# S5 output products moved from a block's last chunk to the head of the next block

## What was changed

A tile's output products leave chunk 15 of their own block and stand at the head of the next block, straight in front of the next tile's input products; the eighth tile's stand at the head of the first V block. They write bank 3 of `main` (`s5_y`) and not `side`. So they wait until the turned rows of the block before have been copied out of that bank (`t_free`), and the turn in chunk 1, which writes bank 3, waits for the add of the source (`side_free`). The input products no longer wait for `side_free`, the first tile's aside. VectorE's add moves from chunk 15 to chunk 0 of the next block, behind the low part of chunk 3. ScalarE's Gelu moves from the front of the first V block to its chunk 2. The first tile is taken out of the loops of TensorE and VectorE.

```diff
+        s5_y = main[:, 3, 0:T]
...
-        C_AT = CH - 1
...
+            def s5_inputs(i):
+
+                if isinstance(i, int):
+                    pe.wait_ge(side_free, 1)
+                pe.wait_ge(su_ready, i + 1)
+                pe.wait_ge(bt_in, i * 64 + 64)
+                for r in range(2):
+                    for j in range(SJ):
+                        rows = slice(32 * j, 32 * j + 32)
+                        mm = pe.matmul(side[:, j, r * T:(r + 1) * T], s5_bt[rows, r, :],
+                                       s5_u[rows, :], start=True, stop=True)
+                        if r == 1:
+                            mm.then_inc(s5_bmm, 1)
+
+            def s5_outputs(i):
+
+                pe.wait_ge(s5_cprime, i + 1)
+                pe.wait_ge(s5_done, i * SJ + SJ)
+                for r in range(2):
+                    for j in range(SJ):
+                        mm = pe.matmul(s5_y[32 * j:32 * j + 32, :], s5_cp[:, j, r, :],
+                                       s5_h[j][:, r * T:(r + 1) * T], start=(r == 0), stop=(r == 1))
+                mm.then_inc(s5_cmm, 1)
+
+            def s5_block(i):
 
                 for c in range(CH):
                     if c == 0:
-                        s5_inputs()
-                    if c == C_AT:
-                        s5_outputs()
+                        if not isinstance(i, int):
+                            pe.wait_ge(t_free, i + B_QK - 1)
+                            s5_outputs(i - 1)
+                        s5_inputs(i)
                     if c == T_AT:
+                        pe.wait_ge(side_free, i + 1)
                         turn_rows(i + (B_QK - 1), i + (B_QK - 1))
                     chunk_in(i + B_QK, c)
 
+            s5_block(0)
+            with pe.Fori(1, B_V - B_QK) as i:
+                s5_block(i)
...
             def v_block(i):
 
                 for c in range(CH):
+                    if c == 0 and isinstance(i, int) and i == 0:
+                        pe.wait_ge(t_free, B_V - 1)
+                        s5_outputs(FT - 1)
                     if c == T_AT and isinstance(i, int) and i == 0:
+                        pe.wait_ge(side_free, FT + 1)
                         turn_rows(B_V - 1, B_V - 1)
...
-            act.wait_ge(side_free, FT + 1)
-            act.activation(br[:, SSM0:SSM0 + FT, :], br[:, SSM0:SSM0 + FT, :],
-                           ACT.Gelu_apprx_tanh).then_inc(gelu_done, 1)
...
+                    if c == 2 and isinstance(i, int) and i == 0:
+                        act.wait_ge(side_free, FT + 1)
+                        act.activation(br[:, SSM0:SSM0 + FT, :], br[:, SSM0:SSM0 + FT, :],
+                                       ACT.Gelu_apprx_tanh).then_inc(gelu_done, 1)
...
+            def add_source(f):
+
+                dve.wait_ge(s5_cmm, f + 1)
+                y = br[:, SSM0 + f, :] if isinstance(f, int) else br[:, bass.ds(f + SSM0, 1), :].rearrange(
+                    "p f t -> p (f t)")
+                dve.scalar_tensor_tensor(y, y, pars[:, bass.ds(f + PC["ssm_d"][0], 1)], s5_y,
+                                         ALU.mult, ALU.add).then_inc(side_free, 1)
+
             def s5_block(i):
 
                 for c in range(CH):
                     low(i + B_QK, c + LEAD)
+                    if c == 0 and not (isinstance(i, int) and i == 0):
+                        add_source(i - 1)
...
-                    if c == C_AT:
-                        dve.wait_ge(s5_cmm, i + 1)
-                        y = br[:, SSM0 + i, :]
-                        dve.scalar_tensor_tensor(y, y, pars[:, bass.ds(i + PC["ssm_d"][0], 1)], side[:, 0, 0:T],
-                                                 ALU.mult, ALU.add).then_inc(side_free, 1)
```

More of the change, by code:

```diff
@@ L1179, in s5_block @@
                             dve.tensor_tensor(hs, s5_m1, s5_m2, ALU.subtract).then_inc(s5_done, 1)
-                    if c == 3 * SJ - 1 and not isinstance(i, int):
+                    if c == 3 * SJ - 1 and not (isinstance(i, int) and i > 0):
                         dve.wait_ge(s5_cprime, i + 1)
@@ L1184, in s5_block @@
                         take_source(i + 1)
-                    if c == C_AT:
-                        dve.wait_ge(s5_cmm, i + 1)
-                        y = br[:, SSM0 + i, :]
-                        dve.scalar_tensor_tensor(y, y, pars[:, bass.ds(i + PC["ssm_d"][0], 1)], side[:, 0, 0:T],
-                                                 ALU.mult, ALU.add).then_inc(side_free, 1)
-            with dve.Fori(0, B_V - B_QK - 1) as i:
+            s5_block(0)
+            with dve.Fori(1, B_V - B_QK - 1) as i:
                 s5_block(i)
@@ L1199, in v_block @@
                     low(i + B_V, past + c + LEAD)
+                    if c == 0 and isinstance(i, int) and i == 0:
+                        add_source(FT - 1)
                     if c in Y_AT and isinstance(i, int) and i == 0:
```

## The program it belongs to

```python
u = rmsnorm(h, g_pre)                      # 256 tokens x 4096
p = u @ w_in                               # 4096 x 12296: inputs and gates of all four mixers
...
bu = einsum('gph,blgh->blgp', b_bar, su)   # S5 "input products", 64 groups
states = linear_scan(lam_bar, bu)          # along the 256 tokens
y = einsum('ghp,blgp->blgh', c, states).real   # S5 "output products"
y = gelu(y + d_skip * su)
y = y * sigmoid(y @ w_glu + b_glu)
...
mixed = concat(o_fox, o_sb, o_ssm, o_lru) @ w_out
return h + rmsnorm(mixed, g_post)
```

## Where the time went without the edit

| | |
|---|---|
| time, median of three runs | 1537.79 us (1537.73 to 1538.79) |
| profiled execution: own time, span | 1538.43 us, 1536.7 us |
| TensorE matmul busy | 1517.2 us, 99% of the span |
| VectorE, ScalarE busy | 939.3 us (61%), 871.0 us (57%) |
| mean granted TensorE clock | 0.998 |
| TensorE's share of the chain that ended last | 97% |

### Profiler output for the unedited kernel

One profiled execution on the slowest core, in us unless ns is written; L12 is line 12 of the kernel. 1 busy time (PEld: TensorE's weight loads), 2 busy tenths in 40 slices (PEclk: granted clock), 3 DMA queues, 4 the chain that ended last, 5 costly groups with the idle time before them and its releaser, 6 DMA issues.

```text
span 1536.7 us, 22006 instructions
## 1 busy us (share of the span) xinstructions
PE 1517.2 (99%) x7090; PEld 1248.3 (81%) x7090; DVE 939.3 (61%) x1173; ACT 871.0 (57%) x1177; POOL 88.4 (6%) x130
## 2 busy tenths in 40 slices
PE   8999999999999999999999999999999999999996
PEld 6888887788887788888888888888888888888885
DVE  6544468898888995566554445545566444444445
ACT  6644476667766666676664444556667443444442
POOL 0000011111201110000000000000000000000000
PEclk9999999999999999999999999999999999999999
DMA  8566656566665656566665555565556866666674
GB/s 299 139 191 191 191 171 184 182 182 183 184 186 182 202 173 197 180 183 198 186 191 177 174 168 177 152 190 177 164 173 214 270 191 195 194 194 194 192 231 180
DMA packets 86108, 291.30 MB, mean 190 GB/s; under 512 B 9904, under 2 KB 13232, under 8 KB 86064
## 3 DMA queue, kind: packets, MB, share of 16 engines
q1 hardware_dynamic: 78480, 281.05, 60.9%
q10 hardware_dynamic: 7584, 9.69, 1.9%
HBM read 286.51 MB, written 4.19 MB: 189 GB/s over the span
## 4 chain that ended last, share of the span: by engine, by line
PE 97%; DVE 1%; DMA 1%; issue 0%; ACT 0%; SPq 0%; DVEq 0%
PE main L289 30%; PE main L291 30%; PE main L290 30%; PE main L314 1%; DMA w_raw<-in_wall 1%; PE main L438 1%; PE side L391 1%; PE main L440 0%; PE side L346 0%; DVE w_lo L910 0%; PE side L460 0%; PE side L402 0%; PE side L426 0%; DVE br L1392 0%; PE side L481 0%
## 5 line engine op out<-in xcount | busy, mean ns | idle before, releaser
L910 DVE TENSOR_TENSOR w_lo<-w_raw,w_hi 128x1024 fp32r<-128x1024 f32 x520 | 643.4, 1242 | 561.8 <-ACT w_hi L562 561.4
L562 ACT ACTIVATE w_hi<-w_raw 128x1024 fp32r<-128x1024 f32 x520 | 548.6, 1057 | 563.1 <-PE main L291 531.9
L289 PE MATMUL main<-w_hi,acts 128*128 128x512 f32 x2032 | 802.0, 395 | 2.7 <-DVE acts L1041 2.6
L291 PE MATMUL main<-w_hi,acts 128*128 128x512 f32 x2032 | 792.0, 390 | 0.0
L290 PE MATMUL main<-w_lo,acts 128*128 128x512 f32 x2032 | 791.3, 389 | 0.0
L289 PEld LDWEIGHTS main<-w_hi,acts 128*128 128x128 f32 x2032 | 381.6, 188 | 87.3 <-issue 4.0
L291 PEld LDWEIGHTS main<-w_hi,acts 128*128 128x128 f32 x2032 | 381.4, 188 | 80.6
L290 PEld LDWEIGHTS main<-w_lo,acts 128*128 128x128 f32 x2032 | 381.9, 188 | 76.5
L1443 POOL TENSOR_TENSOR scr<-scr 128x256 f32<-128x256 f32 x32 | 31.3, 978 | 491.4 <-ACT scr L654 491.4
L571 ACT ACTIVATE cross<-main,small 128x512 f32<-128x512 f32 x40 | 27.6, 689 | 29.1 <-PE main L291 29.1
L1169 DVE TENSOR_TENSOR_SCAN vals<-small,vals 128x256 f32<-128x256 f32 x64 | 41.2, 684 | 0.0
(11 more groups left out here) (262 smaller groups left out, 781.9 us busy)
## 6 DMA issues: line engine op xcount, KB each, us to landing
w_raw<-in_wall SPq DMA_DIRECT2D x512, 512.0 KB, 3.6
br<-in_x SPq DMA_DIRECT2D x16, 256.0 KB, 7.9
w_raw<-in_wglu SPq DMA_DIRECT2D x8, 512.0 KB, 4.2
out<-br SPq DMA_DIRECT2D x7, 512.0 KB, 2.7
br<-in_gpost ACTq DMA_DIRECT2D x8, 256.0 KB, 4.4
vals<-in_x ACTq DMA_DIRECT2D x8, 256.0 KB, 5.0
scr<-in_x ACTq DMA_DIRECT2D x8, 256.0 KB, 4.5
scr<-in_bt ACTq DMA_DIRECT2D x32, 32.0 KB, 2.5
```

The lines of the kernel that those rows point to most:

```text
L289: pe.matmul(main[:, bank0 + a, :], u_h, wh, start=(k == 0), stop=False)
L291: mm = pe.matmul(main[:, bank0 + a, :], u_l, wh, start=False, stop=(k == NK - 1))
L562: act.activation(w_hi[:, c % RING, :], w_raw[:, c % RING, :], ACT.Copy).then_inc(hi_ready, 1)
L910: dve.tensor_tensor(w_lo[:, c % RING, :], w_raw[:, c % RING, :], w_hi[:, c % RING, :].bitcast(F32), ALU.subtract).then_inc(lo_ready, 1)
```

## On the chip

The edit cost 0.69% of the run time.

The changed kernel takes 1548.75 us, the median of six runs (1548.29 to 1549.18), against 1538.15 for the kernel before beside it: 10.6 us more, a ratio of 1.0069 (95% interval 1.0059 to 1.0079). The forecast was 1546.8.

A forecast was written before the change was run, and what follows sets the result against it. TensorE, busy for 99% of the span, was taken as the bound, so its waits add to the end. Terms: 5 x 1.6 + 0.9 + 0.2 = 9.1 us more, to 1546.8 us, range 1543.0 to 1549.5.

The forecast's parts named there:

- middle seams: Five borders between middle tiles' blocks: each about 1.6 us longer (1.69, less some 0.1 for slower matmuls).
- the add was late: VectorE's add (0.47 us) stands behind chunk 3's low part, itself behind ScalarE's copies, table load and five activations.
- The slack of the ring: At the turn in chunk 1: waiting for the add behind chunk 3's low part costs about 1.6 us per such seam.
- First seam: Border of the first two tiles: loses only about 0.9 us, as a 0.7 us wait for the old add goes.
- the 0.7 us: TensorE's wait for the old add at the first seam, expected to go and save 0.7 us.
- Last seams: Last border between tiles: some 0.2 us lost, lacking a 1.28 us table load; border into V blocks: even.
- The other side: Seams between tiles: an early add leaves no turn wait, saving 2.6 us, to 1535.2; chance of faster 0.04.
- The quarter: Seven seams between tiles: joining output and input products saves perhaps a quarter of the 1.08 us detour at each.

## Afterwards

### Why the prediction was right, and where it was short

The prediction said: slower by 9.1 us, to 1546.8, within 1543.0 to 1549.5, because the turn (TensorE's transposes of the finished rows in chunk 1 of a block) would wait for the add of the source, which VectorE does only behind the low part of the weights of chunk 3 (made by VectorE from ScalarE's high part of the same weights). The kernel takes 1548.75 us against 1538.15, 10.6 us more. The direction and the mechanism held, and the range did, near its upper end. The loss sits where it was forecast, at the seams: the stretches around the border of two blocks, at which one tile's output products and the next tile's input products now stand together. Two terms of the sum were short, those of the first and of the middle seams. (The sum starts from the 1537.79 us known then and by its own terms ends at 1546.9; the kernel before took 1538.15 beside the changed one.)

**The main cause is the place of one VectorE instruction.** With only the add of the source moved in front of the low part of chunk 3, and all else as the change has it, the kernel takes 1536.0 us, and the profiled span falls from 1547.1 to 1534.7 us. The seven waits of the turn for the add (11.1 us in total) are gone there. The products keep their new place and their new PSUM bank in that run, so neither of these costs the time by itself; the wait that the new bank forces between the add and the turn does.

**Why the add was late, as forecast.** The add's data were ready early: at the seam of the second and the third tile, the last projection matmul ahead of the output products starts at 300.15 us, the last pair of these products at 301.15, and the add at 306.63, 6.48 us after that matmul. With the add put first it starts 1.68 us after the same matmul (298.21 to 299.89). From 300.18 to 305.49 VectorE does nothing: it waits 5.31 us for ScalarE's high part of chunk 3, and then makes the low part, because its program has that ahead of the add. The Trainium skill ("TensorE: Matmul & The Clock Gate", section "Architectural detail: the array is 16× 32×32, not 1× 128×128") calls the queues of ScalarE and VectorE strictly first-in, first-out; the trace agrees: the add, whose data were there, stayed behind a low part that was still waiting. ScalarE's high part is late for the same reason: a table load of 1.28 us and five activations stand in its program ahead of that high part. With ScalarE's high part put ahead of its five activations, and VectorE's order left alone, the kernel took 1538.11 us, so the loss needs both orders, and to undo either one takes nearly all of it away.

**The slack of the ring did not help, as forecast.** Low parts are made up to three chunks ahead, in a ring of four slots, and chunk 3's own matmuls had room to spare. The turn in chunk 1 had none, so tying it to the low part of chunk 3 took all of that lead away. The kernel before, with its products untouched and with only a wait of the turn for that low part, took 1570.06 us, 31.4 more. The waits themselves, 20.2 us by the gaps in front of the eight turns, reach the end of the kernel in full; the rest is a lower clock of TensorE behind seven of them, about 1.65 us each.

**Middle seams: forecast 1.6 us each, measured 1.71.** The forecast built the turn's start from the low part and the add and left out the hand-over from VectorE to TensorE: the add ends at 307.10 and the turn starts at 307.35, 0.25 us later. Against that stand about 0.14 of small shifts the other way (the add starts at 306.63, 0.09 us before the low part's shown end); five such seams make 0.55 us of the shortfall.

**First seam: forecast 0.9 us, measured 1.45; this step failed.** It counted as gained the 0.7 us in which the second tile's input products had waited for the old add. That wait did go, but VectorE's lateness there, its cause, stayed: it runs four low parts in a row, from 247.55 before and from 247.49 after, each time for 5.17 us. VectorE's timelines of the kernel before and of the changed one there:

```profile
...
247.55 5.17 DVE L910 TENSOR_TENSOR w_lo<-w_raw,w_hi 128x1024 fp32r<-128x1024 f32 x4
...
```

```profile
...
247.49 5.17 DVE L922 TENSOR_TENSOR w_lo<-w_raw,w_hi 128x1024 fp32r<-128x1024 f32 x4
...
```

Before, the output products filled TensorE's time in front of chunk 15; now chunk 15 follows at once and waits for its own low part. The changed kernel's waits of the weight loads from 205 to 256 us, and its matmuls there:

```profile
...
PEld main L289 <- DVE w_lo L922: 0.7, 2, 0.5
...
```

```profile
...
248.28 0.39 PE L291 MATMUL main<-w_hi,acts 128*128 128x512 f32 x1
248.76 0.50 PE L289 MATMUL main<-w_hi,acts 128*128 128x512 f32 x1
...
```

The step from 248.28 to 248.76 is 0.48 us in place of 0.23. From turn to turn the first seam was 0.76 us longer than the next one before (47.76 against 47.00) and is 0.50 longer after (49.21 against 48.71), so some 0.26 us were gained and not 0.7. With the add moved forward it is still 0.53 us longer than its neighbours (47.26 against 46.73), so this has nothing to do with the turn. Why VectorE is late there stays open.

**Last seams: forecast 0.2 and nothing, measured 0.28 and 0.03.** The seventh seam, between the last two tiles, is the one without a table load, because the eighth tile's block stands outside ScalarE's loop and each pass of the loop loads the table at its head. The forecast's own terms, 1.6 less a load of 1.28, would have given 0.3. Measured from the row copy to the first table activation, a seam with the load is 1.41 us longer than this one (2.00 against 0.59). The Trainium skill ("ScalarE activation tables: per-element evaluation and per-set limits", section "Table sets in the compiler and the runtime") says that the compiler places table loads per block, here a block of the program and not of columns; the trace agrees, with seven loads for the seven passes of the loop and none for the block behind it.

**The other side, had the turn not waited.** The prediction's strongest case for a faster kernel was that joined products save a quarter of 1.08 us at seven seams and 0.7 once, to 1535.2. With the add moved forward the kernel takes 1536.0 us, 0.9983 of the kernel before (0.9974 to 0.9992), so that case came true in the main: 46.73 us from turn to turn in place of 47.00, 0.27 saved at each of six seams. The quarter had been a guess that no row priced, so that it was met is in part luck. The 0.7 did not come: the first seam fell by 0.50 us (47.76 to 47.26), of which 0.27 is the joining and only 0.23 the old wait.

### What to carry to other kernels

When a result goes into a shared buffer, look up whose order now decides when that buffer comes free: an instruction that is ready early may stand behind one that waits for another engine. Put the short instruction that frees a buffer ahead of the one that runs ahead for later chunks; here, where VectorE stood idle at that point anyway, that alone is worth 12.4 us of span. The lead of a ring protects only what waits for the ring at the right distance: a consumer at chunk 1 that is made to wait for the preparation of chunk 3 gives two chunks of lead away.

### What the runs showed of the hardware that was not expected

The granted clock of TensorE fell behind one wait and not behind another. In the changed kernel the turn waited 1.79 us and the clock stayed at 1.00 (the third number from the right, for the stretch behind the turn's start):

```profile
...
307.30:309.70 2.40, 2.35 (x15) 2.11 (x16) 2.37 (x4) 2.19 (x6) 0.29 (x1) 1.00 0.71 203
...
```

With the turn of the kernel before held until the low part of chunk 3, it waited 2.40 us, and the clock was 0.50 from 266.5 to 268.1 us, 1.2 GHz of 2.4, which cost about 1.65 us more at each of seven turns. The Trainium skill ("TensorE: Matmul & The Clock Gate", section "What's actually happening") names 1.2 GHz for an idle TensorE and 2.4 GHz for a busy one; the trace shows both levels, by steps of 0.43 and 0.23 us for 512 columns.

A second table load appeared where ScalarE's work was only reordered. With the high part, a plain copy, ahead of the tables at the head of the loop, each pass of the loop shows a load of 1.28 us in front of the copy and another in front of the tables, 14 loads in place of 7. With that further load the turn was still some 0.13 us late at six seams. The Trainium skill ("ScalarE: Activation LUTs", section "What ACT_TABLE_LOAD costs") puts a load at 1283 ns and, with a drain, at 2.66 us in all; the load itself is 1283 ns here too, but in the changed kernel a seam with it runs only 1.41 us longer from row copy to tables than the seam without, and here the measurement decides.
